# Key norms of the RWKV preparation as sums per token on 16 columns, brought back to feature order by products with the identity

**Profile.** One profiled execution on the slowest core, in us unless ns is written; L12 is line 12 of the kernel. 1 busy time (PEld: TensorE's weight loads), 2 busy tenths in 40 slices (PEclk: granted clock), 3 DMA queues, 4 the chain that ended last, 5 costly groups with the idle time before them and its releaser, 6 DMA issues.

```text
span 1788.4 us, 26739 instructions
## 1 busy us (share of the span) xinstructions
PE 1684.4 (94%) x10986; PEld 1397.2 (78%) x10986; DVE 1015.6 (57%) x1276; ACT 739.4 (41%) x1019; POOL 139.2 (8%) x155
## 2 busy tenths in 40 slices
PE   7998998989899999999998989899998999999996
PEld 6777897778677888888776766688887788888885
DVE  4589564664666543434488864455636755434346
ACT  4544543363425232324267744523634441423231
POOL 5110110000000000000025620000000000000000
PEclk9998999999999999999999999799999999999998
DMA  5220002344022333233232220053530233333231
GB/s 193 71 83 25 4 4 97 130 131 129 25 94 87 103 94 100 91 105 118 83 130 79 86 71 12 1 189 94 156 104 22 96 96 105 95 95 104 88 127 59
DMA packets 41161, 159.73 MB, mean 89 GB/s; under 512 B 4560, under 2 KB 4688, under 8 KB 39632
## 3 DMA queue, kind: packets, MB, share of 16 engines
q1 hardware_dynamic: 41040, 158.03, 28.1%
HBM read 153.81 MB, written 4.19 MB: 88 GB/s over the span
## 4 chain that ended last, share of the span: by engine, by line
PE 80%; DVE 13%; ACT 4%; issue 2%; DMA 0%; POOL 0%; SPq 0%; DVEq 0%; ACTq 0%; POOLq 0%
PE bank L569 24%; PE bank L571 23%; PE bank L570 23%; DVE w_lo L1664 2%; DVE h L1680 1%; PE bank L731 1%; PE bank L1067 1%; DVE nbh L1725 1%; PE bank L941 1%; DVE act_lo L1677 1%; ACT w_hi L1194 1%; PE bank L750 1%; PE bank L744 1%; DVE sconv L1680 1%; DVE lnst L1993 1%
## 5 line engine op out<-in xcount | busy, mean ns | idle before, releaser
L1664 DVE TENSOR_TENSOR w_lo<-w_raw,w_hi 128x1024 fp32r<-128x1024 f32 x263 | 326.8, 1244 | 312.5 <-ACT w_hi L1194 309.8
L569 PE MATMUL bank<-act_lo,w_hi 128*128 128x512 f32 x1048 | 418.1, 399 | 31.8 <-DVE w_lo L1664 16.2
L1194 ACT ACTIVATE w_hi<-w_raw 128x1024 fp32r<-128x1024 f32 x263 | 278.9, 1061 | 361.5 <-PE bank L571 347.4
L570 PE MATMUL bank<-act_hi,w_lo 128*128 128x512 f32 x1048 | 413.0, 394 | 0.0
L571 PE MATMUL bank<-act_hi,w_hi 128*128 128x512 f32 x1048 | 412.7, 394 | 0.0
L569 PEld LDWEIGHTS bank<-act_lo,w_hi 128*128 128x128 f32 x1048 | 200.2, 191 | 80.6 <-issue 18.0
L570 PEld LDWEIGHTS bank<-act_hi,w_lo 128*128 128x128 f32 x1048 | 200.2, 191 | 42.3 <-issue 1.2
L571 PEld LDWEIGHTS bank<-act_hi,w_hi 128*128 128x128 f32 x1048 | 199.9, 191 | 42.5
L569 PE MATMUL bank<-w_lo,aux_hi 128*128 128x512 f32 x576 | 224.5, 390 | 5.3 <-DVE act_lo L1677 5.3
L570 PE MATMUL bank<-w_hi,aux_lo 128*128 128x512 f32 x576 | 224.2, 389 | 0.0
L571 PE MATMUL bank<-w_hi,aux_hi 128*128 128x512 f32 x576 | 224.1, 389 | 0.0
(11 more groups left out here) (355 smaller groups left out, 2087.5 us busy)
## 6 DMA issues: line engine op xcount, KB each, us to landing
w_raw<-weights SPq DMA_DIRECT2D x263, 512.0 KB, 3.6
gb<-ln_rows SPq DMA_DIRECT2D x6, 1024.0 KB, 5.8
stage<-x_feat SPq DMA_DIRECT2D x4, 512.0 KB, 6.0
h<-x_tok SPq DMA_DIRECT2D x1, 2048.0 KB, 8.7
stage<-mem_feat SPq DMA_DIRECT2D x2, 1024.0 KB, 5.7
spill<-h SPq DMA_DIRECT2D x1, 2048.0 KB, 7.2
h<-spill SPq DMA_DIRECT2D x1, 2048.0 KB, 7.9
out<-h SPq DMA_DIRECT2D x4, 512.0 KB, 2.6
```

Of the source, the lines that this page charges most:

```text
L569: pe.matmul(o, whi, xlo, start=first, stop=False)
L570: pe.matmul(o, wlo, xhi, start=False, stop=False)
L1194: act.activation(w_hi[:, s], w_raw[:, s], ACT.Copy).then_inc(S("w_hi_done"), 1)
L1664: dve.tensor_tensor(w_lo[:, s], w_raw[:, s], f(w_hi[:, s]), ALU.subtract).then_inc(S("w_split"), 1)
```

**Old kernel.**

| what | value |
|---|---|
| time, median of 3 runs | 1790.54 us (1789.36 to 1792.71) |
| time of the profiled execution | 1790.46 us |
| its span in the profile | 1788.4 us |
| TensorE busy (PE) | 1684.4 us, 94% of the span |
| VectorE busy (DVE) | 1015.6 us, 57% |
| ScalarE busy (ACT) | 739.4 us, 41% |
| chain that ended last, by engine | PE 80%, DVE 13%, ACT 4% |
| 60 to 180 us: PE, DVE, ACT busy | 110.15, 99.71, 58.35 us |
| 150 to 160 us: PE, DVE busy, granted clock | 6.46, 9.72 us, 0.89 |
| 160 to 170 us: PE, DVE busy, granted clock | 8.29, 9.59 us, 0.60 |

**Computes.**

```python
    heads = lambda t: t.reshape(bsz, seqlen, RWKV_HEADS, RWKV_HEAD_DIM)
    kk = heads(k * k_k)
    kk = kk / jnp.maximum(jnp.linalg.norm(kk, axis=-1, keepdims=True), 1e-12)
    k = k * (1.0 + (a - 1.0) * k_a)
    ...
    def step(state, inp):
        r_t, w_t, k_t, v_t, kk_t, a_t = inp
        sa = jnp.einsum('bhvk,bhk->bhv', state, -kk_t)
        state = (state * w_t[:, :, None, :] + sa[..., None] * (kk_t * a_t)[:, :, None, :]
                 + v_t[..., None] * k_t[:, :, None, :])
        return state, jnp.einsum('bhvk,bhk->bhv', state, r_t)
```

**Modification.** The operands of the norm product change sides: the squares of 128 tokens become the stationary block, and two columns of `bdones` (one for each head) stream past. The sums of a half then lie with the tokens on the partitions, 16 columns in one bank (2 tiles x 4 token blocks x 2 heads). ScalarE takes the root of 128x16 values and VectorE the maximum and the reciprocal of them. `norms_back` multiplies each column, repeated 64 times, with the identity, in 16 products of 128 tokens for a half; the result lies in two banks in feature order, and VectorE multiplies the keys with it straight from PSUM. The new step stands after `project(3)` for b = 0, and before the third of the four tiles of `project(7)` for b = 1. The order of PSUM banks, the groups of semaphores and the places of VectorE's steps change with it.

```diff
@@ TILES
-        TILES += [IN0[0], IN0[1], ("rdec0", 2), ("ra0", 2), IN0[2], ("rss0", 2), IN0[3], ("rbon0", 2), IN0[4],
-                  IN0[5], ("rdec1", 2), ("ra1", 2), IN0[6], ("rss1", 2), IN0[7], ("rprod0", 10), ("rtok0", 8), ("rw0", 2),
+        TILES += [IN0[0], IN0[1], ("rdec0", 2), ("ra0", 2), IN0[2], ("rss0", 1), IN0[3], ("rnb0", 2), ("rbon0", 2), IN0[4],
+                  IN0[5], ("rdec1", 2), ("ra1", 2), IN0[6], ("rss1", 1), ("in0_7", 2), ("rnb1", 2), ("in0_7", 2), ("rprod0", 10), ("rtok0", 8), ("rw0", 2),
@@ TensorE
             def norms(b):
+
                 pe.wait_ge(S("r_kksq"), b + 1)
+                o = take(f"rss{b}", 0)
                 for j in range(2):
-                    o = take(f"rss{b}", j)
-                    pe.matmul(o[:], bdones[:], s_fwd[:, j], start=True, stop=True).then_inc(S("mixer_mm"), 1)
+                    for m in range(NT):
+                        at = 2 * (NT * j + m)
+                        last = pe.matmul(o[:, at:at + 2], s_fwd[:, j, m * P:m * P + P], bdones[:, 0:P:RD], start=True,
+                                         stop=True)
+                last.then_inc(S("mixer_mm"), 1)
+
+            def norms_back(b):
+
+                pe.wait_ge(S("r_norm"), b + 1)
+                for j in range(2):
+                    o = take(f"rnb{b}", j)
+                    for m in range(NT):
+                        for q in range(2):
+                            at = 16 * b + 2 * (NT * j + m) + q
+                            last = pe.matmul(o[RD * q:RD * q + RD, m * P:m * P + P],
+                                             small[:, at:at + 1].to_broadcast([P, RD]), ident[:], start=True, stop=True)
+                    last.then_inc(S("mixer_mm"), 1)
@@
                 project(3)
+                norms_back(0)
                 bonus(0)
...
                 norms(1)
-                project(7)
+                project(7, {2: lambda: norms_back(1)})
@@ ScalarE
             def norms(b):
-                for j in range(2):
-                    act.wait_ge(*made("rss", 2 * b + j + 1))
-                    done(act.activation(NBH[b][:, j], bank(f"rss{b}", j)[:], ACT.Sqrt), "rss_out")
+                act.wait_ge(*made("rss", b + 1))
+                done(act.activation(small[:, 16 * b:16 * b + 16], bank(f"rss{b}", 0)[:, 0:16], ACT.Sqrt), "rss_out")
@@ VectorE
-            def normalised(b, part):
-
-                dve.wait_ge(S("rss_out"), 2 * b + part + 1)
-                step(dve.tensor_scalar(NBH[b][:, part], NBH[b][:, part], 1e-12, None, ALU.max))
-                step(dve.reciprocal(NBH[b][:, part], NBH[b][:, part]))
-                step(tt(NBT[b][:, part], NBT[b][:, part], NBH[b][:, part], MUL))
+            def norm_scales(b):
+
+                dve.wait_ge(S("rss_out"), b + 1)
+                norm = small[:, 16 * b:16 * b + 16]
+                step(dve.tensor_scalar(norm, norm, 1e-12, None, ALU.max))
+                done(dve.reciprocal(norm, norm), "r_norm")
+
+            def normalised(b):
+
+                for j in range(2):
+                    dve.wait_ge(*made("rnb", 2 * b + j + 1))
+                    done(tt(NBT[b][:, j], NBT[b][:, j], bank(f"rnb{b}", j)[:], MUL), "rnb_out")
@@ VectorE's loop over the 22 tiles
-                if i == 10:
-                    normalised(0, 0)
+                if i == 9:
+                    norm_scales(0)
                 if i == 11:
-                    normalised(0, 1)
+                    normalised(0)
                     scaled_keys(1)
...
-                if i == 18:
-                    normalised(1, 0)
+                if i == 17:
+                    norm_scales(1)
                 if i == 19:
-                    normalised(1, 1)
+                    normalised(1)
```

More of the change, by code:

```diff
@@ L153 @@
          "cmean": "c", "csum": "c", "crb": "c"}
-for _name in "rss rbon rprod rtok rw lru ryt rz rback stok slast sxt sbt scb sst yoff sbc sy rsum rbc".split():
+for _name in "rss rnb rbon rprod rtok rw lru ryt rz rback stok slast sxt sbt scb sst yoff sbc sy rsum rbc".split():
     GROUP[_name] = _name
@@ L890, in even_mixer, with project @@
             def even_mixer():
-                def project(n):
+                def project(n, between={}):
                     feature_major(IN0[n][0], IN0[n][1], act_hi, act_lo, T,
-                                  ready=(lambda k: (S("x_split"), k // 2 + 1)) if n == 0 else None)
+                                  ready=(lambda k: (S("x_split"), k // 2 + 1)) if n == 0 else None, between=between)
                 project(0)
```

**Predicted.** TensorE and VectorE were taken to bind by turns. 10.8 us given back on TensorE against 6 us added made 4 to 5 us gained, passing through to 1786.3 us, range 1783 to 1790.5 us.

**Outcome.** Run time stayed within half a per cent, down by 0.47%.

| kernel | median us | runs | ratio to the kernel before (95% interval) |
|---|---|---|---|
| before | 1791.12 | 1789.36 to 1792.71, 5 runs | |
| changed | 1783.94 | 1780.38 to 1785.44, 5 runs | 0.9953 (0.9943 to 0.9964) |

The change makes the kernel 7.2 us faster by the medians. By the ratio it is 8.4 us, with an interval of 6.4 to 10.2 us; both are a gain of some 0.4%. The profiled execution of the changed kernel took 1780.53 us, near its fastest, with a span of 1778.8 us, so its span overstates the gain (1788.4 - 1778.8 = 9.6 us).

A forecast was written before the change was run, and what follows sets the result against it.

The forecast's parts named there:

- Faster: Whole kernel: faster by over 0.2%, chance 0.58; within 0.2% had 0.34, slower by over 0.2% had 0.08.
- TensorE's added work: On TensorE: norm products 4 to 5 us, 32 products back 4 to 7 us, old 3.8 us gone; net about 6 us more.
- Remainder waits: TensorE, busy with projections, waits 3.9 us for weight remainders from VectorE; some 3 us of it given back.
- Bank wait: Within the chunk products TensorE waits for PSUM banks until VectorE's loop ends; the whole 5.3 us given back.
- Clock: Right behind the bank wait the clock was granted at 0.60; about 2.5 us return if TensorE doesn't stop.
- The sum in the stage: 10.8 us given back against 6 us added: 4 to 5 us gained at the end of the first half's chunk products.
- Nothing later changes: After the chunk products TensorE is nearly always busy until the output projection, so the gain should pass through unchanged.

**Why the prediction was right or wrong.**

The main cause of the measured gain is VectorE's time in the second half (b = 1) of the RWKV preparation. The maxima and reciprocals of 128x512 values, 15.1 us in both halves, shrank to 0.9 us, so VectorE's loop over the tiles ends earlier and TensorE waits 0.5 us instead of 5.3 us for the banks of its chunk products. With only VectorE's maxima and reciprocals narrowed, on the old products and roots, which leaves out the true reciprocals, the kernel took 1782.8 us beside 1792.0 us of the kernel before. With the wide operations put back into the changed kernel, results unused, the wait was 5.1 us again and the kernel took 1789.1 us instead of 1783.9 us; with the change in the second half alone it took 1784.3 us, with the change in the first half alone 1792.7 us beside 1792.0 us of the kernel before. Below, the stage is the time from the first norm product to VectorE's first bonus product of b = 1, 102.9 us before and 97.4 us after.

Point by point:

- Faster, and by which mechanism in the stage: right. The forecast put the gain on the bank wait and on the half clock behind it, with the half b = 1 as the one that counts; the single halves show just this.
- TensorE's added work, put at about 6 us net, was mis-sized. Measured: the new norm products 1.84 us for each half against 1.88 us of the old ones, where 4 to 5 us against 3.8 us had been put; the products back 1.9 us for each half, 3.8 us in all, where 4 to 7 us had been put. Net 3.8 us by these records. Making each product back twice moved the first copy out of the banks by 3.6 us, so they are paid in full, 1.8 us for each half.
- Remainder waits, "some 3 us" given back: they fell from 3.9 to 0.8 us, but 1.3 us of a new wait for the 16 reciprocals replaced a part. The projections ended 1.0 us later than before (150.81 and 149.82 us), where 3.8 us added less 1.8 us of waits would be 2.0 us. From the first norm product to there TensorE was busy for 77.3 us instead of 74.6 us, 2.6 us more and not 3.8; where the other 1.2 us went isn't shown.
- Bank wait, 5.3 us given back in full: 4.8 us. The last 0.5 us and what lies ahead of it are not VectorE's any more: VectorE waits 3.03 us for ScalarE's gelu and weight rounding.
- Clock, 2.5 us: 1.5 us on the path. From the end of the bank wait to the bonus products took 12.1 us before and 10.6 us after (161.71 to 173.85 and 157.81 to 168.42 us), although the records of the slow groups shrank by 2.2 us together; TensorE's weight loads for the transposes now waited 1.1 us in all for VectorE.
- The sum in the stage, 4 to 5 us forecast: 5.5 us measured. That it is so near is in part luck, as the terms above miss by 0.5 to 2.2 us each, some one way and some the other.
- "Nothing later changes": this is the step that failed. The forecast of 4 us in all ended at 1786.3 us; measured were 1783.9 us and, again, 1783.8 us, 7.2 and 7.5 us below the kernel before. The forecast gain was 4.2 us from 1790.5 us; about 1.3 us of what it lacked lie in the stage, where TensorE's added work had been put too high, and some 2 us arise behind the stage, where not one instruction differs. In the traces TensorE was idle for 83.2 us there in both kernels, but busy for 1530.1 us before and 1525.9 us after, for the same instructions. Two pieces of this are stretches in which TensorE was granted 1.2 GHz: before, the clock was 0.72 in 286 to 292 us and 0.79 in 538 to 546 us; in both traces of the changed kernel it was 1.00 through the same work. With the wide operations put back the stage was as long as before and the kernel still 2.9 us faster.

What stays open is why. What follows the stage took 1609.1 to 1609.7 us in the two traces of the changed kernel and the one with the wide operations put back, 1612.2 to 1613.8 us in all others. The kernel that makes the products back twice has the same order of banks as those three and took 1612.2 us, so that order isn't the explanation by itself. The medians don't follow these traces: beyond what the stage gave, five of the six altered kernels lie 1.2 to 3.1 us below the kernel before, also the one with the old order of banks and the one with the long stage, and only the one changed in the first half alone doesn't (-0.2 us). With one or two traces of each kernel, and 2 to 6 us of spread between its runs, the cause of a gain behind the stage stays open, and whether it would last. The 5.5 us of the stage are shown; the 2 us behind it are only seen.

**What to carry to other kernels.**

A reciprocal or another slow elementwise operation on values that are copies of each other is worth doing on the distinct ones, if the way back is cheap and the engine that saves is the one whose program ends late at a wait: of two equal halves here one gave all and the other nothing. Before one more microsecond is taken from that engine, look at what ends its own last wait; here ScalarE's gelu already stood behind it. And work added to the busiest engine is to be priced as fully paid where that engine sets the pace: it was when the wide operations were gone, while with the change in the first half alone the products back only shortened the wait behind them (4.2 us for 5.3 us).

**What the runs showed of the hardware.**

- A reciprocal of 128x512 f32 values took 3353 ns on VectorE and one of 128x16 took 252 ns, so (3353 - 252) / 496 = 6.3 ns for each column more; a product of two 128x512 tensors took 0.69 us.
- The pace of small f32 products went with the columns of the stationary block. 16 records with a stationary block of 128 columns and 2 streamed columns took 1.84 us, 0.115 us each, and 16 records with 128 and 128 columns took 1.95 us in the kernel before, so streaming 2 or 128 columns made little difference. 32 records with 64 stationary columns and 128 streamed ones took 1.97 us, 0.062 us each, half as long. These also went to the lower and the upper 64 output partitions by turns, and no run separates the two. The Trainium skill, page "TensorE: Matmul & The Clock Gate", section "LDWEIGHTS (loading the stationary operand)", states that a load takes about P / 1.2 ns for P columns, whatever the rows: an estimate of 107 and 53 ns by its figure. The pace in the trace agrees, 8 to 16% above it; the records of single loads, which overlap, last 187 to 192 and 132 to 137 ns.
- Half clock came behind a wait and outlasted it. With VectorE's part alone TensorE was idle for 2.24 us up to 137.91 us, then busy without a pause, and the granted clock was 1.00 in 136 to 138 us, 0.50 in 139 to 142 us and 1.00 in 142.5 to 145 us.
- Equal waits didn't always bring it. Behind the same wait of 1.73 us the first product's record lasted 0.76 us in the kernel before, with a granted clock of 0.79 in the 8 us around it, and 0.47 us in the changed kernel, with 1.00.
